# Attention steps of two groups of key tiles in the first half of each sequence

## The edit

A new table `step` lists the attention steps as ranges of groups. In the first eight pairs of a sequence (`DOUBLE_UP_TO = 8`) a step has up to two groups of one pair of heads, never of two; the first pair of heads of pair 1, and all pairs from the ninth on, have steps of one group. A table `values` gives the groups whose value products each step does: those up to two behind the last group of the step. The number of groups, their products, the buffers and the waits' meaning are as before; the number of steps that `make_plan` spreads over an iteration is smaller in the first eight pairs.

```diff
--- before.py
+++ after.py
@@ -21,7 +21,7 @@
 N_CORES = 8
 N_PT = 2
 N_VS = 5
-VS_AHEAD = 2
+DOUBLE_UP_TO = 8
 
 COL = {"fq": 0, "fk": 512, "fv": 1024, "fz": 1536, "ff": 2048, "rq": 2056, "rk": 2568, "rv": 3080, "rz": 3592}
 
@@ -77,6 +77,29 @@
         self.first.append(len(self.of))
         self.n = len(self.of)
 
+        self.step = []
+        self.step_of_pair = []
+        for p in range(self.n_pairs):
+            self.step_of_pair.append(len(self.step))
+            width = 2 if p % self.NP < DOUBLE_UP_TO else 1
+            for hp in range(4):
+                lo = self.number(p, hp, 0)
+                hi = lo + p % self.NP + 1
+                while lo < hi:
+                    k1 = min(lo + width, hi)
+                    if p % self.NP == 1 and hp == 0:
+                        k1 = lo + 1
+                    self.step.append((lo, k1))
+                    lo = k1
+        self.step_of_pair.append(len(self.step))
+        self.step += [(self.n, self.n + 1), (self.n + 1, self.n + 2)]
+
+        self.values = []
+        lo = 0
+        for k0, k1 in self.step:
+            self.values.append((lo, max(lo, k1 - 2)))
+            lo = max(lo, k1 - 2)
+
     def number(self, p, hp, jj):
         return self.first[p] + hp * (p % self.NP + 1) + jj
 
@@ -129,16 +152,18 @@
         s = clock["step"]
         clock["step"] += 1
         last = gr.first[p + 1] if p is not None else gr.n
-        if p is not None and s == gr.first[p]:
+        k0, k1 = gr.step[s]
+        if p is not None and k0 == gr.first[p]:
             plan.append(("aw", p, 0))
             plan.append(("w", p, 0))
-        while clock["vs"] < last and clock["vs"] <= s + VS_AHEAD:
+        while clock["vs"] < last and clock["vs"] < gr.values[s][0] + N_VS:
             plan.append(("vs", clock["vs"], 0))
             clock["vs"] += 1
         plan.append(("att", s, 0))
-        if s >= 2 and gr.is_last(s - 2):
-            pp, hp, jj = gr.of[s - 2]
-            plan.append(("nrm", 4 * pp + hp, 0))
+        for k in range(*gr.values[s]):
+            if gr.is_last(k):
+                pp, hp, jj = gr.of[k]
+                plan.append(("nrm", 4 * pp + hp, 0))
 
     stages = iteration_stages()
     for it in range(TP + 4):
@@ -152,9 +177,9 @@
                     here.append((stage, it - 1, part))
             elif 0 <= tile[who] < 2 * TP:
                 here.append((stage, tile[who], part))
-        n = gr.first[C + 1] - gr.first[C] if C is not None else (2 if it == TP + 2 else 0)
+        n = gr.step_of_pair[C + 1] - gr.step_of_pair[C] if C is not None else (2 if it == TP + 2 else 0)
         total = sum(COST.get(x[0], 0.0) for x in here)
-        early = min(n, 2)
+        early = min(n, 1 if C is not None and gr.step[gr.step_of_pair[C]][1] > gr.first[C] + 1 else 2)
         rest = n - early
         spent, given = 0.0, 0
         for entry in here:
@@ -494,10 +519,11 @@
                         m = e.matmul(pj[b][:, h * 128:(h + 1) * 128], lhsT=rqkT[:, h, :], rhs=st_b[:, h, :], start=False, stop=True)
                     m.then_inc(pj_full[b], 1)
                 elif stage == "att":
-                    if g >= 2:
-                        values(g - 2)
-                    if g < gr.n:
-                        scores(g)
+                    for k in range(*gr.values[g]):
+                        values(k)
+                    for k in range(*gr.step[g]):
+                        if k < gr.n:
+                            scores(k)
                 elif stage == "mt":
                     e.wait_ge(mulf_done, 4 * (g // 2 + 1))
                     e.wait_ge(gn_done, g + 1)
@@ -561,10 +587,12 @@
                         e.wait_ge(vs_full, gr.number(p - 1, 3, 0) + 1)
                     e.activation(out=VA[:, g % NT, :, 0:64], in_=bank[:, :].rearrange("p (h d) -> p h d", h=FOX_HEADS),
                                  func=AF.Copy).then_inc(pj_taken[b], 1)
-                elif stage == "att" and g < gr.n:
-                    e.wait_ge(s_full, g + 1)
-                    n = 384 if gr.is_last(g) else 512
-                    e.activation(out=PT[:, g % N_PT, :, 0:n], in_=pS[g % 2][:, :, 0:n], func=AF.Exp, scale=0.125).then_inc(pt_full, 1)
+                elif stage == "att":
+                    for k in range(*gr.step[g]):
+                        if k < gr.n:
+                            e.wait_ge(s_full, k + 1)
+                            n = 384 if gr.is_last(k) else 512
+                            e.activation(out=PT[:, k % N_PT, :, 0:n], in_=pS[k % 2][:, :, 0:n], func=AF.Exp, scale=0.125).then_inc(pt_full, 1)
                 elif stage in ("osq0", "osq1"):
                     half = int(stage[3])
                     if half == 0 and g > 0:
```

## The program it belongs to

```python
logits = jnp.einsum('bhqd,bhkd->bhqk', qb, kb) * scale
logits = logits + c[:, :, q0:q1, None] - c[:, :, None, :q1]
logits = jnp.where(kpos <= qpos, logits, -jnp.inf)
p = jax.nn.softmax(logits, axis=-1)
outs.append(jnp.einsum('bhqk,bhkd->bhqd', p.astype(vb.dtype), vb))
```

## The kernel as it stood

| | before |
|---|---|
| timed, median of 3 runs | 2234.42 us (2226.27 to 2234.44) |
| the profiled execution, its time | 2225.78 us |
| its span on the slowest core (core 3) | 2224.2 us |
| TensorE busy | 2080.2 us (94%) |
| ScalarE busy | 1437.0 us (65%), of it exponentials 1069.1 us (1088, 997 ns each) |
| GpSimd busy | 1349.4 us (61%) |
| VectorE busy | 1138.5 us (51%) |
| chain of waits: TensorE | 83% of the span |
| granted TensorE clock, mean | 0.989 |

### Its profile

How to read it: one execution, slowest core, us unless ns; L and a number is a source line. 1 busy time by engine, 2 the same in 40 slices (tenths; PEclk the granted TensorE clock), 3 DMA queues, 4 the chain that set the end, 5 groups by cost and what they waited for, 6 DMA issues and landing times.

```text
span 2224.2 us, 65374 instructions; the slowest of 8 cores (2216.4 to 2224.2 us)
## 1 busy us (share of the span) xinstructions
PE 2080.2 (94%) x22656; PEld 1252.6 (56%) x22656; DVE 1138.5 (51%) x2818; ACT 1437.0 (65%) x1888; POOL 1349.4 (61%) x2158
## 2 busy tenths in 40 slices
PE   1789999999999999999999999999999999999986
PEld 0455555666665656556565555566666565656643
DVE  0477666555554445344347766655555444533412
ACT  0133455666677777888873345566667777788784
POOL 4344565666666667667664456666666666766653
PEclk9899999999999999999999999999999999999998
DMA  9912111111110111011011211111111011100101
GB/s 119 140 42 79 61 61 61 58 45 52 61 61 30 46 48 61 30 33 61 30 40 62 79 61 61 61 61 42 53 60 61 30 53 41 61 30 23 40 1 67
DMA packets 44088, 120.48 MB, mean 54 GB/s; under 512 B 5504, under 2 KB 13824, under 8 KB 43776
## 3 DMA queue, kind: packets, MB, share of 16 engines
q1 hardware_dynamic: 38016, 105.81, 14.4%
q0 software_dynamic: 5760, 10.50, 4.2%
HBM read 93.24 MB, written 33.55 MB: 57 GB/s over the span
## 4 chain that ended last, share of the span: by engine, by line
PE 83%; issue 5%; DMA 4%; DVE 3%; ACT 3%; POOL 2%; DVEq 0%; SPq 0%; ACTq 0%; POOLq 0%
PE pj L391 28%; PE pS L407 14%; PE pO L431 12%; PE pj L514 11%; PE pj L460 10%; PE pj L381 3%; DMA W<-w_in 2%; PE pS L412 2%; ACT PT L567 2%; DMA xin<-x 1%; DVE gret L668 1%; PE pj L485 1%; POOL VS L808 1%; PE pj L479 1%; PE pj L448 1%
## 5 line engine op out<-in xcount | busy, mean ns | idle before, releaser
L567 ACT ACTIVATE PT<-pS 128x1024 bf16<-128x1024 f32 (+1 forms) x1088 | 1069.1, 997 | 456.4 <-PE pS L407 348.6
L808 POOL TENSOR_TENSOR VS<-VA,w 128x260 bf16<-128x260 bf16 x1088 | 711.6, 675 | 249.4 <-ACT w L539 152.2
L391 PE MATMUL pj<-W,uT 128*128 128x512 bf16 x3072 | 767.2, 383 | 18.4 <-DMA W<-w_in 10.4
L431 PEld LDWEIGHTS pO<-VS,PT 128*128 128x128 bf16 x8448 | 393.5, 98 | 221.2 <-issue 94.3
L431 PE MATMUL pO<-VS,PT 128*128 128x65 bf16 x8448 | 445.1, 194 | 32.1 <-ACT PT L567 12.7
L391 PEld LDWEIGHTS pj<-W,uT 128*128 128x128 bf16 x3072 | 263.7, 98 | 340.7 <-issue 112.2
L407 PE MATMUL pS<-QT,KT 64*128 64x256 bf16 (+1 forms) x4352 | 421.3, 272 | 0.0
L460 PE MATMUL pj<-uT,W 128*128 128x256 bf16 x2048 | 257.5, 275 | 7.7 <-DVE gret L668 7.1
L514 PE MATMUL pj<-WO,mixT 128*128 128x512 bf16 x1024 | 257.9, 385 | 5.0 <-DVE mixT L716 5.0
L460 PEld LDWEIGHTS pj<-uT,W 128*128 128x128 bf16 x2048 | 189.4, 98 | 50.9 <-issue 30.8
L746 POOL TENSOR_TENSOR qk<-t_cos,t_sin 128x256 bf16<-128x256 f32 x128 | 93.4, 730 | 163.5 <-DVE t_sin L596 163.1
(11 more groups left out here) (77 smaller groups left out, 2007.4 us busy)
## 6 DMA issues: line engine op xcount, KB each, us to landing
xin<-x SPq DMA_DIRECT2D x64, 512.0 KB, 3.6
xres<-x SPq DMA_DIRECT2D x64, 512.0 KB, 4.1
y<-o_sb SPq DMA_DIRECT2D x64, 512.0 KB, 3.0
W<-w_in POOLq DMA_DIRECT2D x24, 256.0 KB, 28.5
cst<-cossin SPq DMA_DIRECT2D x64, 64.0 KB, 4.0
W<-w_in POOLq DMA_DIRECT2D x8, 258.0 KB, 19.2
WO<-w_out POOLq DMA_DIRECT2D x8, 256.0 KB, 49.4
g2t<-g SPq DMA_DIRECT2D x1, 512.0 KB, 11.0
```

What stands on the lines that cost most here:

```text
L391: m = e.matmul(pj[b][:, :], lhsT=uT[(g // 2) % 2][:, kc, (g % 2) * 128:(g % 2 + 1) * 128], rhs=W[:, kc, COL[stage]:COL[stage] + 512], star ...
L431: m = e.matmul(pO[:, o:o + 65], lhsT=PT[:, k % N_PT, hh, c0:c0 + 128], rhs=VS[:, k % N_VS, x, hh, :], start=(jj == 0 and x == 0 and r == 0 ...
L567: e.activation(out=PT[:, g % N_PT, :, 0:n], in_=pS[g % 2][:, :, 0:n], func=AF.Exp, scale=0.125).then_inc(pt_full, 1)
L808: e.tensor_tensor(out=VS[:, g % N_VS, :, :, :], in0=VA[:, 2 * jj:2 * jj + 2, 2 * hp:2 * hp + 2, :], in1=bcast_ap(w[:, 2 * jj, 2 * hp:2 * h ...
```

## Measured

Slower: a run takes 0.57% more time than it did.

The changed kernel took 2247.47 us (median of 6 runs) beside 2234.07 us for the kernel before on the same chip; the ratio is 1.0057, with a 95% interval of 1.0032 to 1.0082, so it is slower by 7 to 18 us. The profiled execution of the changed kernel has a span of 2238.3 us on the slowest core, core 1.

The account below looks back on a forecast made before the run. The prediction took TensorE to bound the kernel in the first eight pairs. It set 18 us saved on score and value products against 8 us of added gate waits: 10 us less than before, 2224 us, between 2207 and 2242 us.

Parts of the forecast that it names:

- TensorE's saving is the kernel's: First eight pairs: 18 us saved on TensorE, less 8 us of added gate waits, make the kernel 10 us faster.
- each run of score or value products has a fixed price: Double steps: 0.11 us for scores, perhaps 0.07 us for values, paid once for two groups; 18 us counted over 126 steps.
- TensorE bounds the doubled pairs: First eight pairs: from 180 to 700 us TensorE is busy but for waits, the largest group 4.9 us for the gate.
- the waits for the retention gate: TensorE's waits for the gate on VectorE: to grow by some 0.25 us in each of 32 tiles, 8 us over both sequences.
- two exponentials ahead of the tanh make the gate late: ScalarE's queue: two exponentials of about 1.0 us each stand together ahead of the tanh that the gate needs.
- at worst the price belongs to each group and nothing is saved: Rival: no saving, every tile waits 0.6 us more, 20 us in all, 2254 us; slower by over 0.5% had 0.18.

## Afterwards

### Why the prediction was wrong

The prediction was 2224 us, between 2207 and 2242 us; the kernel took 2247.47 us, so neither the direction nor the range held.

Main cause: the attention steps were what TensorE did while VectorE and ScalarE freed its banks and GpSimd scaled its values, and steps half as many and twice as long no longer stand where they covered those waits. The stretch that counts, called the doubled pairs here, runs from the cumulative-sum products of pair 1 to those of pair 9, in both sequences; its times are medians of eight cores. With the steps placed as in the change, but values and scores alternating inside them again, it took 907.0 us against 887.5 before: 19.5 us for the placement alone. Even by the timed runs that kernel is slower than the one before (ratio 1.0072, 1.0048 to 1.0097). Pairing values with values and scores with scores gave back only 9.8 us of it (897.2 us). The difference, 9.7 us, is most of the 0.57%.

The step of the prediction that failed is that TensorE's saving is the kernel's, with some 8 us of waits against it: of 25 us saved 9.8 reached the time, and the gaps between TensorE's records grew by 29.5 us. Step by step:

- That each run of score or value products has a fixed price, which a double step pays once for two groups: right, and undersized. The prediction counted 18 us, 0.11 us for the scores and at most 0.07 us for the values of a double step. In the traces eight score products took 0.543 us in place of 0.650 (0.107 less), sixteen value products 0.600 in place of 0.694 (0.094 less): 0.20 us in each of the 126 double steps (63 in each sequence, as counted), 25 us. Score products use 64 rows of the array and all others 128. The Trainium skill, TensorEngine Tiling (Array Packing), Key Properties, says that changing the tiling mode drains TensorE; the saving of 0.107 us at the scores agrees with that, though no run here changes the rows alone.
- That TensorE bounds the doubled pairs, so that its saving is the kernel's: this step fell. Undoing the pairing alone lengthened the doubled pairs by 9.8 us and not by 25, as the gaps between TensorE's records shrank from 61.6 to 48.2 us. A TensorE that is 0.2 us earlier at each step comes to the same bank before it is free. That it was busy for 431 of 447 us in one core's second sequence before only says that the waits were covered, not that the engines it waits for could have been earlier. (The prediction read it from 180 to 700 us of the slowest core, where the doubled pairs of the first sequence lie from some 115 to 556 us.)
- That the waits for the retention gate (a tanh on ScalarE, then VectorE, which frees the bank of its projection) grow by 0.25 us in each of 32 tiles, 8 us in all: the mechanism was right, and the size of this term is what turned the sign. TensorE's gaps in the doubled pairs grew by 29.5 us, from 32.1 to 61.6. The gate's waits at the two stages that take its bank make rather more than half of it: on one core, in the second sequence, 17.2 us in place of 8.8, so by estimate some 17 us over both sequences, where the prediction had 8. The rest, some 12 us, the prediction put at nothing: waits for other banks, and 2.7 us in each sequence for the scaled values on GpSimd.
- That two exponentials ahead of the tanh make the gate late: right for about half of the gate's growth. With the tanh put between them, the doubled pairs took 891.0 us and the gate's waits on that core 13.3 us. The other half goes with the steps that no longer lie between the gate's projection and the stage that wants its bank: in the one place followed, in pair 7, 1.34 us of them were gone and the bank came 0.54 us later. With the steps held back and given just ahead of that stage, the two waits were 6.3 us, less than before, and the doubled pairs took 889.9 us. Both kernels come back to the time of before (ratios 1.0013 and 1.0003, intervals across 1), and neither below it: with the steps held TensorE's gaps are still 51.4 us against 32.1 before, so most of the 25 us turned into other waits.
- That at worst the price belongs to each group and nothing is saved: this did not happen. The price was saved, and the loss came all the same; that the 2254 us given for this case lie near the measured time is chance.

The terms, for both sequences: 25 us saved and 29.5 us of new gaps give 4.5 us. The measured 9.7 us leave about 5 us. Some 1.5 us are the low clock in pair 7 (below). For the rest there is an estimate: a wait is counted from the end of the record before it, and records overlap by about 0.17 us; one core's second sequence has 14 more waits than before, some 2.4 us for each sequence. With both the terms come to 10.8 us, about one more than measured.

### What to carry to other kernels

Work that one engine can do at any time, like these attention steps, has two uses: its own result, and covering the latency of the other engines' work between dependent stages. Before merging such work to save a price per switch, look at what stands in each covered place, and place the larger pieces just ahead of the stages that wait; even spacing by cost does not know them. A saving on an engine that is almost always busy is worth its full size only if the engines that free its buffers have room to become earlier too: look at their queues, not at the share.

### What the runs showed of the hardware

TensorE's clock halved behind a wait of under 2 us, though not behind each. The stretches around a wait of 1.78 us for the gate, on core 3 of the changed kernel in pair 7 of the first sequence (busy time of TensorE, its weight loads, VectorE, ScalarE and GpSimd; then the granted clock, DMA share and GB/s):

```profile
500.00:504.00 4.00, 2.10 (x22) 1.33 (x21) 2.99 (x5) 1.51 (x3) 2.31 (x3) 1.00 0.61 199
504.00:508.00 4.00, 4.00 (x39) 2.42 (x38) 0.19 (x2) 1.73 (x2) 0.00 (x0) 0.57 0.18 64
```

TensorE was busy for 2.10 of 4 us, and then ran at 1.2 GHz for most of the next 4 us; eight score products there took 0.86 us in place of 0.54. In the changed kernel each core had four such waits, in pairs 6 and 7 of both sequences, 32 in all; 11 were followed by the low clock: in pair 7 on seven of the eight cores in the first sequence and on three in the second, and once in pair 6. In the second sequence the doubled pairs of those three cores took 452.5 us and those of the other five 451.0. What decides between them no run shows. Between 150 and 2100 us no core had it in the kernel before or in any of the four experiments.

VectorE's last retention operation, which reads two SBUF tensors, takes 346 ns where no GpSimd compute instruction overlaps it, and 627 ns before and 650 ns after where one does (means, core 5). The change moved GpSimd's scaled values onto it: 75 of its 256 instructions overlap them, at 641 ns, and 35 did before, at 587; 186 overlap some GpSimd instruction, and 142 did before. The group's row of the changed kernel, core 5 (busy time, mean in ns):

```profile
L716 DVE SCALAR_TENSOR_TENSOR mixed<-o_ret,bn,gret 128x128 bf16<-128x128 f32 x256 | 130.0, 567 | 3.2 <-POOL gret L825 3.0 <-PE pj L416 0.2
```

Before, it was 113.2 us at 502 ns. The Trainium skill, SBUF — State Buffer, Who interferes with whom, says that a VectorE instruction with two SBUF inputs contends with a GpSimd instruction that reads SBUF; the trace agrees for the scaled values, but the 38 instructions that overlap GpSimd's state update (`st_f`) or its 128x1 operations (`so`) alone take 339 ns, before and after. No run shows whether these 17 us lie on the path of any wait; the kernel with the steps held back has them too (130.0 us at 567 ns) and comes to the time of before.
